# Sorted experts with 64-token slots, and a gather in rows, in a two-layer decoder kernel

## The chip, the cores and the metric

One core of one Trainium2 chip runs the whole kernel. The metric is the device time of one execution in microseconds. All arithmetic is float32; products whose operands are stored as fp32r run one matmul of 512 columns in about 0.23 us.

## What is computed

Two layers of a hybrid decoder over 256 tokens of width 1024. Layer 0 has two kinds of attention, an output projection, a layer norm, a dense SwiGLU feed-forward of 2816 columns and a layer norm. Layer 1 has an indexer-selected attention, an output projection, a layer norm, and then what this change is about, the top-2-of-8 experts:

```python
def moe_swiglu(x, router, w_gate, w_up, w_down):
    logits = (xt @ router).astype(f32)
    top_v, top_i = lax.top_k(logits, TOP_K)            # 2 of 8 experts
    gates = jax.nn.softmax(top_v, axis=-1)
    combine = jnp.sum(jax.nn.one_hot(top_i, N_EXPERTS) * gates[..., None], axis=1)
    for e in range(N_EXPERTS):
        y = y + combine[:, e:e + 1] * (silu(xt @ w_gate[e]) * (xt @ w_up[e])) @ w_down[e]
```

The result goes through one more residual sum and layer norm. 512 token-expert pairs are spread over eight experts, 64 on average.

## The kernel before

**Split products.** A float32 product is computed from high and low parts. ScalarE casts a tensor to fp32r (the high part, line 601, the helper `copy`), VectorE (DVE) subtracts the high part from the original (the low part, line 928, the helper `low`), and PE adds three products: high x high (L1442), high x low (L1443), low x high (L1444). The low part of a weight chunk overwrites the loaded chunk in place.

**The expert stage.** It takes the last 60% of the span. Each expert has room for CAP = 128 tokens. Its 2816 hidden columns are worked in NC = 11 chunks of 256. Per chunk, SP's queue loads 2 MB of gate and up weights (`gu`, four slots) and 1 MB of down weights (`dn`, four slots). ScalarE makes three high parts of 128x2048, DVE three low parts. PE forms gate and up side by side in one bank (`moe_up`: 8 k-steps x 3 matmuls of 512 columns, in two halves; the second half waits for the second low part), ScalarE takes Silu of the gate (L818), DVE multiplies by up (L1329, `hh`), PE turns the 128x256 result in two transposes (`moe_turn`, L1774), ScalarE and DVE make its high and low part (`hT_hi`, `hT_lo`), and PE adds the down products over all chunks in banks 4 and 5 (`moe_down`: 12 matmuls).

**Order.** Each engine runs a stream written out by hand, the same list of steps on PE, ScalarE and DVE. In step q (2 to 12), where q of 11 and 12 are chunks 0 and 1 of the next expert:

- PE: `moe_up(q)`, `moe_turn(q-1)`, `moe_down(q-2)`; the turns of the picks at q = 3, the gather of the next expert at q = 7, `scatter` at the end;
- ScalarE: `moe_hi_dn(q-1)`, `moe_hi_up(q+1, 0)`, `moe_hT_step(q-1)`, `moe_hi_up(q+1, 1)`, `moe_silu_step(q)`;
- DVE: `moe_lo_dn(q-1)`, `moe_lo_up(q+1, 0)`, `moe_hTl_step(q-1)`, `moe_lo_up(q+1, 1)`, `moe_h_step(q)`; `make_picks` for the next expert at q = 5, `take_ye` at q = 12, four `add_scattered` at the end.

The step list is a loop body on each engine (`Fori`) that runs for seven experts, and once more, shortened, for the last. SP issues loads in the same order, two chunks ahead.

**Gather and scatter.** `make_picks` (L1311) compares each token's rank in the expert with 0 to 127 and makes a 0/1 matrix `pick`. `gather` (L1792) multiplies x's high and low parts, 128 columns at a time, with `pick` as the moving operand: 8 blocks x 2 token tiles x 2 parts = 32 matmuls, which give the tokens transposed at once. ScalarE and DVE split the result (`xg_hi`, `xg_lo`). `scatter` (L1811, L1812) multiplies the expert's output (`ye_hi`, `ye_lo`) by the turned picks, and DVE adds it to y with the gate as factor (L1351). If an expert has over 128 tokens, a second pass over all eight runs.

## Time and profile before

| | us |
|---|---|
| median of 3 runs | 1361.49 (1351.61 to 1362.48) |
| the profiled execution | 1358.55 |
| its span | 1356.7 |
| PE busy in the span | 1269.5 (94%) |
| DVE busy | 964.2 (71%) |
| ScalarE busy | 743.2 (55%) |
| on the chain that ended last | PE 85%, DVE 8%, ScalarE 3% |

Durations of matmuls overlap in the profile, so the time that one takes in a stream is read from start to start. The same holds for VectorE, where an operation that waits for nothing starts a little before the end of the one ahead of it. Most of the span is a loop with a strict period, so one turn of it can be read for seven.

### The profile page before, as it was taken

How to read it: one execution, taken by the hardware profiler on the slowest of the kernel's cores; microseconds unless marked ns; L12 is line 12 of the kernel's file. 1: busy time of each engine (PE TensorE's matmuls, PEld its weight loads, DVE VectorE, ACT ScalarE, POOL GpSimd, SP SyncE). 2: the span in 40 equal slices, each digit the busy share in tenths (PEclk: the TensorE clock that was granted, in tenths of full speed). 3: DMA queues.
4: the chain of work that ended last, by engine and by line, in shares of the span. 5: the costliest groups of instructions: out<-in, count | busy, mean ns of one | idle time of the engine just before them, and what ended most of it. 6: DMA issues, size and time to landing. Idle time of an engine off the chain costs nothing.

```text
span 1356.7 us, 16742 instructions
## 1 busy us (share of the span) xinstructions
PE 1269.5 (94%) x6052; PEld 1042.7 (77%) x6052; DVE 964.2 (71%) x1109; ACT 743.2 (55%) x845; POOL 18.1 (1%) x16
## 2 busy tenths in 40 slices
PE   6989989999979887999999999999999999999993
PEld 5978778888767746788788787788787787787782
DVE  4445664444336535878978978978988988988984
ACT  3243334444302504767767767767767667667771
POOL 0000000000001300000000000000000000000000
PEclk9965799999979895999999999999999999999997
DMA  9350044656350321698798788789789779779760
GB/s 360 127 217 1 32 169 193 239 237 240 141 217 24 132 94 50 259 404 323 307 391 336 306 379 347 311 362 361 310 349 376 308 336 390 310 327 395 311 279 33
DMA packets 43935, 348.78 MB, mean 257 GB/s; under 512 B 5264, under 2 KB 11760, under 8 KB 18416
## 3 DMA queue, kind: packets, MB, share of 16 engines
q1 hardware_dynamic: 38592, 334.93, 61.3%
q10 hardware_dynamic: 5296, 13.24, 2.7%
q8 instruction: 28, 0.46, 0.1%
q14 instruction: 19, 0.16, 0.0%
HBM read 347.08 MB, written 1.07 MB: 257 GB/s over the span
## 4 chain that ended last, share of the span: by engine, by line
PE 85%; DVE 8%; ACT 3%; issue 3%; DMA 0%; DVEq 0%; ACTq 0%
PE ps L1442 23%; PE ps L1444 22%; PE ps L1443 22%; PE ps L1423 6%; PE ps L1542 2%; PE ps L1792 2%; PE ps L1516 2%; DVE gu_lo L928 2%; PE ps L1528 1%; PE ps L1774 1%; ACT moe_up_hi L601 1%; DVE W L1351 1%; DVE dn_lo L928 1%; ACT W L643 1%; PE ps L1430 1%
## 5 line engine op out<-in xcount | busy, mean ns | idle before, releaser
L928 DVE TENSOR_TENSOR gu_lo<-gu,moe_up_hi 128x2048 fp32r<-128x2048 f32 x176 | 402.6, 2288 | 70.0 <-ACT moe_up_hi L601 69.1
L601 ACT CAST moe_up_hi<-gu 128x2048 fp32r<-128x2048 f32 x176 | 336.5, 1913 | 0.0
L1442 PE MATMUL ps<-moe_up_hi,xg_hi 128*128 128x512 f32 x704 | 279.6, 397 | 13.0 <-DVE gu_lo L928 10.9
L1444 PE MATMUL ps<-moe_up_hi,xg_lo 128*128 128x512 f32 x704 | 275.6, 391 | 0.0
L1443 PE MATMUL ps<-gu_lo,xg_hi 128*128 128x512 f32 x704 | 275.1, 391 | 0.0
L928 DVE TENSOR_TENSOR dn_lo<-dn,moe_dn_hi 128x2048 fp32r<-128x2048 f32 x88 | 201.1, 2285 | 12.0 <-ACT moe_dn_hi L601 12.0
L601 ACT CAST hT_hi<-ps 128x256 fp32r<-128x256 f32 x110 | 41.0, 372 | 289.4 <-PE ps L1774 199.5
L601 ACT CAST moe_dn_hi<-dn 128x2048 fp32r<-128x2048 f32 x88 | 168.7, 1917 | 19.3 <-PE ps L1444 19.0
L1443 PE MATMUL ps<-dn_lo,hT_hi 128*128 128x512 f32 x440 | 172.1, 391 | 0.0
L1442 PEld LDWEIGHTS ps<-moe_up_hi,xg_hi 128*128 128x128 f32 x704 | 132.6, 188 | 51.3 <-DVE gu_lo L928 21.7
L1444 PEld LDWEIGHTS ps<-moe_up_hi,xg_lo 128*128 128x128 f32 x704 | 132.6, 188 | 28.5
L1443 PEld LDWEIGHTS ps<-gu_lo,xg_hi 128*128 128x128 f32 x704 | 132.9, 189 | 26.2
L1442 PE MATMUL ps<-moe_dn_hi,hT_hi 128*128 128x512 f32 x352 | 144.3, 410 | 1.7 <-DVE hT_lo L928 1.7
L1444 PE MATMUL ps<-moe_dn_hi,hT_lo 128*128 128x512 f32 x352 | 137.9, 392 | 0.0
L928 DVE TENSOR_TENSOR hT_lo<-ps,hT_hi 128x256 fp32r<-128x256 f32 x110 | 46.0, 418 | 87.8 <-ACT hT_hi L601 87.8
L1443 PEld LDWEIGHTS ps<-dn_lo,hT_hi 128*128 128x128 f32 x440 | 83.0, 189 | 14.5
L1444 PEld LDWEIGHTS ps<-moe_dn_hi,hT_lo 128*128 128x128 f32 x352 | 66.1, 188 | 14.2
L1442 PEld LDWEIGHTS ps<-moe_dn_hi,hT_hi 128*128 128x128 f32 x352 | 66.1, 188 | 13.7 <-DVE hT_lo L928 2.2
L1442 PE MATMUL ps<-ffn_up_hi,xT_hi 128*128 128x512 f32 x176 | 68.7, 391 | 2.3 <-DVE xT_lo L928 1.6
L1444 PE MATMUL ps<-ffn_up_hi,xT_lo 128*128 128x512 f32 x176 | 68.6, 390 | 0.0
L1443 PE MATMUL ps<-gu_lo,xT_hi 128*128 128x512 f32 x176 | 68.5, 389 | 0.0
L643 ACT ACTIVATE W<-W,small 128x128 f32<-128x128 f32 (+1 forms) x80 | 35.3, 443 | 53.2 <-DVE small L1003 53.1
(232 smaller groups left out, 1663.1 us busy)
## 6 DMA issues: line engine op xcount, KB each, us to landing
gu<-in_l_exp_gate_up SPq DMA_DIRECT2D x88, 2048.0 KB, 11.9
dn<-in_l_exp_down SPq DMA_DIRECT2D x88, 1024.0 KB, 12.0
gu<-in_l_ffn_gate_up SPq DMA_DIRECT2D x11, 2048.0 KB, 9.3
dn<-in_l_ffn_down SPq DMA_DIRECT2D x11, 1024.0 KB, 4.7
W<-in_l_w_out ACTq DMA_DIRECT2D x2, 4096.0 KB, 17.7
W<-in_l_w_in SPq DMA_DIRECT2D x4, 1608.0 KB, 13.0
W<-in_l_w_cols SPq DMA_DIRECT2D x5, 1024.0 KB, 12.8
gu<-in_l_cmpk_w SPq DMA_DIRECT2D x1, 2048.0 KB, 18.1
```

The costliest lines, as they stand in the source:

```text
L601: return nc.scalar.copy(dst, src)
L643: nc.scalar.activation(s_sb[:, i % 4, h, 0:wk], s_sb[:, i % 4, h, 0:wk], ACT.Exp, bias=neg[:, i % 2, h:h + 1], accum_out=sums[:, i % 4, h: ...
L928: return v.tensor_tensor(dst, src, hi.bitcast(F32), ALU.subtract)
L1351: v.scalar_tensor_tensor(out=dst, in0=ps[bank][:, :], scalar=comb[:, tt, col], in1=dst, op0=ALU.mult, op1=ALU.add).then_inc(y_added, 1)
L1423: last = mm(dst, lhsT(k), rhs(k), start=(k == 0), stop=(k == KD - 1))
L1430: last = nc.tensor.transpose(ps[2 * tt + r][:, k * P:(k + 1) * P], src[:, tt, (4 * r + k) * P:(4 * r + k + 1) * P], ident)
L1442: mm(dst, a_hi, b_hi, start=start, stop=False)
L1443: mm(dst, a_hi, b_lo, start=False, stop=False)
L1444: return mm(dst, a_lo, b_hi, start=False, stop=stop)
L1516: last = mm(ps[2 * (i % 2) + s // 2][:, (s % 2) * S:(s % 2) * S + wk], q, k, start=True, stop=True)
L1542: last = mm(ps[6][:, s * DH:(s + 1) * DH], pT[:, i % 2, s, kt, :], vv, start=(kt == 0), stop=(kt == qt))
L1792: last = mm(ps[6 + k // 4][:, (k % 4) * P:(k % 4 + 1) * P], src[:, tt, k * P:(k + 1) * P], pick[:, tt, :], start=(tt == 0 and src is xh), ...
```

## The change

- **Sorted slots.** A new routine on VectorE, `sort_slots` (13 small operations), orders the experts by their number of tokens, expert 0 always first, and writes gates, masks, ranks and the experts' numbers in that order. The first four slots (BIG) have room for 128 tokens, the last four (SMALL) for SCAP = 64. SP reads each next expert's number from SBUF and its loop is written out. A second pass runs if a big slot has over 128 tokens, or a small one over 64.
- **Small slots: high and low side by side.** The 64 tokens' high parts and their low parts are two halves of one stationary operand of 128 columns. Up: 8 x 2 matmuls in place of 8 x 3, down: 8 in place of 12. The result has the high rows' sums in partitions 0 to 63 and the low rows' in 64 to 127. ScalarE copies it out whole (`moe_raw_step`, 128x512), PE turns it in four transposes (`moe_turn2`), DVE adds the halves (`moe_sum_step`, a `tensor_reduce` over pairs of PSUM, 512 elements to 256), ScalarE takes Silu of 128 columns, and DVE does the multiply, the copy to the high part and the subtraction for the low part (`moe_hT2_step`), each waiting for the one before. The tokens need no split on DVE: the two halves come from picks of 192 columns, so that high rows land in the first 64 places and low rows in the last.
- **Gather in rows.** The picks are now stationary and x moves: 8 matmuls of 512 columns (`pick_rows`, at q = 7), a copy of each half by ScalarE and DVE (`take_rows`, at q = 8), and 8 transposes (`turn_rows`, at q = 9). This holds for big and small slots.
- The turned picks of a small slot are made by four plain float32 products with the identity in place of two transposes.

The diff, cut to its core:

```diff
+            def slot_id(slot):
+
+                return sp.value_load(slot_ids[0:1, slot:slot + 1], min_val=0, max_val=NE - 1)
+
             def expert(e, count, last, start=0):
 
+                following = None
                 for q in range(start, NC):
                     if q + 2 < NC:
                         load_up(e, count, q + 2)
                     elif not last:
-                        load_up(e + 1, count + 1, q + 2 - NC)
+                        if following is None:
+                            sp.wait_ge(route_done, 1)
+                            following = slot_id((count + 1) % NE)
+                        load_up(following, count + 1, q + 2 - NC)
                     load_down(e, count, q)
+                return following
 
...
+            def moe_raw_step(e, q):
+
+                c = q % NC
+                act.wait_ge(gu_used, NC * (e + 1) + q + 1)
+                wait_for_chunks(act, moe_t, moe_buffer_chunks(e, q))
+                copy(raw[:, c % 2, :], ps[3 if c == 0 else c % 2][:, :]).then_inc(moe_raw, 1)
+
+            def moe_silu2_step(e, q):
+
+                act.wait_ge(moe_sum, NC * e + (q + 1 - NC * BIG))
+                wait_for_chunks(act, moe_h, moe_buffer_chunks(e, q))
+                nc.scalar.activation(sg[:, q % NC % 2, 0:P], hh[:, q % NC % 2, 0:P], ACT.Silu).then_inc(moe_silu, 1)
+
             def moe_silu_step(e, q):
 
                 c = q % NC
@@ -825,6 +863,11 @@
                 copy(hTh[:, q % NC % 2, :, :], ps[2][:, 0:2 * P].rearrange("p (s q) -> p s q", s=2))\
                     .then_inc(moe_hTh, 1)
 
+            def take_rows(e):
+
+                act.wait_ge(rows_pe, e + 1)
+                copy(xg[:, 0:HALF], ps[6][:, :]).then_inc(rows_a, 1)
...
+            def take_xg2(e):
+
+                act.wait_ge(gathered, e + 1)
+                act.wait_ge(gu_used, NC * (e + 1))
+                copy(xgh[:, 0:4, :], ps[6][:, :].rearrange("p (k q) -> p k q", k=4)).then_inc(xg_a, 2)
...
+            def sort_slots():
+
+                key, pos, worst, late = perm[:, 576:584], perm[:, 584:592], perm[:, 592:595], perm[:, 600:608]
+                after = perm[:, 512:576].rearrange("p (a b) -> p a b", b=NE)
+                hot = perm[:, 608:672].rearrange("p (a b) -> p a b", b=NE)
+                found = perm[:, 0:512].rearrange("p (r a b) -> p r a b", a=NE, b=NE)
+                link(v.scalar_tensor_tensor(out=key, in0=route[:, 56:64], scalar=float(NE),
+                                            in1=iota_wide[:, SCAP - 1:SCAP - 1 + NE], op0=ALU.mult, op1=ALU.subtract))
+                link(v.tensor_tensor(after, rep(key, NE), rep_last(key, NE), ALU.is_gt))
+                link(v.tensor_reduce(pos, after, AX.X, ALU.add))
+                link(v.tensor_tensor(hot, rep(pos, NE), rep_last(iota[:, 0:NE], NE), ALU.is_equal))
+                rows = route[:, :].rearrange("p (r b) -> p r b", b=NE)
+                every = bass.AP(rows.tensor, rows.offset, [list(rows.ap[0]), [NE, NE], [0, NE], [1, NE]])
+                link(v.tensor_tensor(found, every, rep(hot, NE), ALU.mult))
+                link(v.tensor_reduce(slots[:, :].rearrange("p (r a) -> p r a", a=NE), found, AX.X, ALU.add))
+                note(copy(slot_ids[:, :], slots[:, 48:56]))
+                note(copy(worst[:, 0:2], slots[:, 56:58]))
+                note(v.tensor_scalar(worst[:, 2:3], slots[:, 56 + BIG:57 + BIG], float(CAP - SCAP), None, ALU.add))
+                late = late.rearrange("p (a b) -> p a b", a=TT)
+                link(v.tensor_scalar(late, rank_s[:, :, BIG:NE], float(SCAP), MOVED, ALU.is_ge, ALU.mult))
+                note(v.tensor_tensor(rank_s[:, :, BIG:NE], rank_s[:, :, BIG:NE], late, ALU.add))
+                link(v.tensor_reduce(cnt, worst, AX.X, ALU.max))
+                copy(overflow[:, :], cnt).then_inc(route_done, 1)
...
+            def moe_sum_step(e, q):
+
+                dve.wait_ge(moe_t, NC * e + q + 1)
+                turned = ps[2][:, :].rearrange("p (b u q) -> p b u q", b=4, u=2)
+                v.tensor_reduce(hh[:, q % NC % 2, :].rearrange("p (b q) -> p b q", b=4),
+                                turned.rearrange("p b u q -> p b q u"), AX.X, ALU.add).then_inc(moe_sum, 1)
+
+            def moe_hT2_step(e, q):
+
+                n = NC * e + q + 1
+                b = q % NC % 2
+                hT = hh[:, b, 0:P].rearrange("p (s q) -> p s q", s=2)
+                dve.wait_ge(moe_silu, n)
+                v.tensor_tensor(hh[:, b, 0:P], sg[:, b, 0:P], hh[:, b, P:2 * P], ALU.mult).then_inc(moe_h, 1)
+                dve.wait_ge(dn_used, NC + moe_buffer_chunks(e, q))
+                dve.wait_ge(moe_h, n)
+                copy(hTh[:, b, :, 0:SCAP], hT).then_inc(moe_hTh, 1)
+                dve.wait_ge(moe_hTh, n)
+                low(hTh[:, b, :, SCAP:CAP], hT, hTh[:, b, :, 0:SCAP]).then_inc(moe_hTl, 1)
+
+            def take_xg2(e):
+                dve.wait_ge(gathered, e + 1)
+                dve.wait_ge(gu_used, NC * (e + 1))
+                copy(xgh[:, 4:8, :], ps[7][:, :].rearrange("p (k q) -> p k q", k=4)).then_inc(xg_v, 2)
+
+            def take_rows(e):
+                dve.wait_ge(rows_pe, e + 1)
+                copy(xg[:, HALF:D], ps[7][:, :]).then_inc(rows_v, 1)
...
-            def expert(e, ex, base, last):
-
+            def expert(e, ex, own_small, next_small, last=False):
+
+                small = [own_small] * NC + [next_small] * 2
                 for q in range(2, NC + 2):
                     up, more = q < NC or not last, q < NC - 1 or not last
                     if q == NC + 1:
                         take_ye(e)
                     if up or q == NC:
                         moe_lo_dn(e, q - 1, last)
+                    if (up or q == NC) and small[q - 1]:
+                        moe_sum_step(e, q - 1)
                     if more:
                         moe_lo_up(e, q + 1, 0)
                     if up or q == NC:
-                        moe_hTl_step(e, q - 1)
+                        (moe_hT2_step if small[q - 1] else moe_hTl_step)(e, q - 1)
+                    if q == NC - 3 and not last:
+                        take_rows(e + 1)
                     if q == NC - 1 and not last:
-                        take_xg(e + 1)
+                        (take_xg2 if next_small else take_xg)(e + 1)
                     if more:
                         moe_lo_up(e, q + 1, 1)
-                    if up:
+                    if up and not small[q]:
                         moe_h_step(e, q)
                     if q == 5 and not last:
 
                         dve.wait_ge(pickT_pe, e + 1)
-                        make_picks(ex + 1, base)
+                        make_picks(ex + 1, next_small, rank_s, mask_s)
 
                 dve.wait_ge(y_added, 4 * e + 4)
                 add_scattered(e, ex)
 
...
-                with dve.Fori(0, NE - 1) as e:
-                    expert(e + first if n else e, e, base, False)
-                expert(first + NE - 1, NE - 1, base, True)
+                if n == 0:
+                    sort_slots()
+                    with dve.Fori(0, BIG - 1) as e:
+                        expert(e, e, False, False)
+                    expert(BIG - 1, BIG - 1, False, True)
+                    with dve.Fori(BIG, NE - 1) as e:
+                        expert(e, e, True, True)
+                    expert(NE - 1, NE - 1, True, True, last=True)
+                else:
...
+            def up_products2(dst, x_both, high, slot, need):
+
+                for h in range(2):
+                    pe.wait_ge(lo_made, need[h])
+                    for k in range(4 * h, 4 * h + 4):
+                        mm(dst, x_both(k), high[h][:, k % 4 * HALF:(k % 4 + 1) * HALF], start=(k == 0), stop=False)
+                        last = mm(dst, x_both(k), gu_lo[slot][:, k * HALF:(k + 1) * HALF], start=False,
+                                  stop=(k == KD - 1))
+                    last.then_inc(gu_used if h else gu_first_used, 1)
+
+            def down_products2(banks, buf, buf_dn, slot, first, final):
+                for s in range(2):
+                    for half in range(2):
+                        c = s * D + half * HALF
+                        mm(ps[banks + half][:, :], hTh[:, buf, s, :], dn_hi[1][:, buf_dn * DN + c:buf_dn * DN + c + HALF],
+                           start=(first and s == 0), stop=False)
+                        last = mm(ps[banks + half][:, :], hTh[:, buf, s, :], dn_lo[slot][:, c:c + HALF],
+                                  start=False, stop=(final and s == 1))
+                return last
+
...
+            def moe_turn2(e, q):
+
+                pe.wait_ge(moe_raw, NC * e + (q + 1 - NC * BIG))
+                pe.wait_ge(moe_hTl, NC * e + q)
+                for b in range(4):
+                    last = nc.tensor.transpose(ps[2][:, b * P:(b + 1) * P], raw[:, q % NC % 2, b * P:(b + 1) * P], ident)
+                last.then_inc(moe_t, 1)
...
-            def gather(e):
+                if small:
+                    done = down_products2(4, q % 2, q % 2, DN_SLOT[q], q == 0, q == NC - 1)
+                else:
+                    done = down_products(4, q % 2, 1, q % 2, DN_SLOT[q], q == 0, q == NC - 1)
+                done.then_inc(dn_used, 1)
+
+            def pick_rows(e, small):
 
                 pe.wait_ge(pick_made, 2 * e + 2)
-                for k in range(KD):
+                for half in range(2):
                     for tt in range(TT):
                         for src in (xh, xl):
-                            last = mm(ps[6 + k // 4][:, (k % 4) * P:(k % 4 + 1) * P],
-                                      src[:, tt, k * P:(k + 1) * P], pick[:, tt, :],
+                            first_slot = SCAP if src is xh else 0
+                            which = pick2[:, tt, first_slot:first_slot + CAP] if small else pick[:, tt, :]
+                            last = mm(ps[6 + half][:, :], which, src[:, tt, half * HALF:(half + 1) * HALF],
                                       start=(tt == 0 and src is xh), stop=(tt == TT - 1 and src is xl))
+                last.then_inc(rows_pe, 1)
+
+            def turn_rows(e):
+
+                pe.wait_ge(rows_a, e + 1)
+                pe.wait_ge(rows_v, e + 1)
+                for k in range(KD):
+                    last = nc.tensor.transpose(ps[6 + k // 4][:, (k % 4) * P:(k % 4 + 1) * P], xg[:, k * P:(k + 1) * P],
+                                               ident)
                 last.then_inc(gathered, 1)
+
+            def turn_picks2(e):
+
+                for tt in range(TT):
+                    dst = ps[3][:, tt * P:(tt + 1) * P]
+                    mm(dst, pick2[:, tt, SCAP:SCAP + CAP].bitcast(F32), ident, start=True, stop=False)
+                    last = mm(dst, pick2[:, tt, 0:CAP].bitcast(F32), ident, start=False, stop=True)
+                last.then_inc(pickT_pe, 1)
...
-            def expert(e, last):
+            def expert(e, own_small, next_small, last=False):
+                small = [own_small] * NC + [next_small] * 2
                 for q in range(2, NC + 2):
                     up = q < NC or not last
                     if q == NC + 1:
 
-                        moe_down(e, NC - 1, last)
+                        moe_down(e, NC - 1, last, own_small)
                     if q == NC and not last:
 
                         pe.wait_ge(xg_v, 2 * e + 4)
+                        if next_small:
+                            pe.wait_ge(xg_a, 2 * e + 4)
                         pe.wait_ge(pickT_a, e + 1)
                     if up:
-                        moe_up(e, q, [moe_up_part(e, q, h) for h in range(2)])
+                        moe_up(e, q, [moe_up_part(e, q, h) for h in range(2)], small[q])
                     if up or q == NC:
-                        moe_turn(e, q - 1)
+                        (moe_turn2 if small[q - 1] else moe_turn)(e, q - 1)
                     if q <= NC:
-                        moe_down(e, q - 2, last)
+                        moe_down(e, q - 2, last, own_small)
                     if q == 3:
-                        turn_picks(e)
+                        (turn_picks2 if own_small else turn_picks)(e)
                     if q == 7 and not last:
-                        gather(e + 1)
+                        pick_rows(e + 1, next_small)
+                    if q == 9 and not last:
+                        turn_rows(e + 1)
                 scatter(e)
 
```

## Rows read from the trace of the kernel before

**Rows 1.** windows (us, busy by engine, PEclk, DMA share, GB/s): one expert
```profile
631.00:731.70 100.70, 99.37 (x462) 81.14 (x461) 86.69 (x66) 70.05 (x61) 0.00 (x0) 1.00 0.84 344
```

**Rows 2.** PE's timeline (start us, us): a resumed chunk; turns of two chunks
```profile
656.02 0.50 PE L1442 MATMUL ps<-moe_up_hi,xg_hi 128*128 128x512 f32 x1 [1.33 <-DVE gu_lo L928]
656.36 0.39 PE L1443 MATMUL ps<-gu_lo,xg_hi 128*128 128x512 f32 x1
656.59 0.40 PE L1444 MATMUL ps<-moe_up_hi,xg_lo 128*128 128x512 f32 x1
...
888.46 0.38 PE L1774 MATMUL ps<-cst,W 128*128 128x128 f32 x2
...
896.87 0.38 PE L1774 MATMUL ps<-cst,W 128*128 128x128 f32 x2
```

**Rows 3.** PE's timeline: ends of the first gather and of a later one
```profile
522.42 0.45 PE L1792 MATMUL ps<-pick,x_hi 128*128 128x128 f32 x1 [1.33 <-DVE pick L1311]
...
529.06 0.41 PE L1792 MATMUL ps<-pick,x_lo 128*128 128x128 f32 x1
...
899.84 0.22 PE L1792 MATMUL ps<-pick,x_hi 128*128 128x128 f32 x1
...
903.36 0.45 PE L1442 MATMUL ps<-moe_up_hi,xg_hi 128*128 128x512 f32 x1
```

**Rows 4.** DVE's timeline: four adds to y, then long and short subtractions
```profile
648.84 2.72 DVE L1351 SCALAR_TENSOR_TENSOR W<-ps,route,W 128x512 f32<-128x512 f32 x4
...
653.68 2.29 DVE L928 TENSOR_TENSOR gu_lo<-gu,moe_up_hi 128x2048 fp32r<-128x2048 f32 x1
655.88 0.42 DVE L928 TENSOR_TENSOR hT_lo<-ps,hT_hi 128x256 fp32r<-128x256 f32 x1
656.22 2.28 DVE L928 TENSOR_TENSOR gu_lo<-gu,moe_up_hi 128x2048 fp32r<-128x2048 f32 x1
```

**Rows 5.** DVE's groups by form, whole span (busy us, mean ns)
```profile
L928 DVE TENSOR_TENSOR ye_lo<-ps,ye_hi 128x512 fp32r<-128x512 f32 x16 | 10.3, 686 | 12.5 <-ACT ye_hi L601 12.5
...
L940 DVE TENSOR_TENSOR dn<-dn,gu 128x120 f32<-128x120 f32 x8 | 2.5, 354 | 0.0
...
L922 DVE COPY gu<-gu 128x120 f32<-128x120 f32 x2 | 0.4, 222 | 0.1
...
L1292 DVE TENSOR_REDUCE route<-W 128x16 f32<-128x128 f32 x1 | 0.3, 286 | 0.0
L1067 DVE TENSOR_TENSOR gu<-gu 128x120 f32<-128x120 f32 x1 | 0.3, 284 | 0.0
```

**Rows 6.** timeline of all engines around the expert's output ye
```profile
638.42 1.07 ACT L601 CAST ye_hi<-ps 128x512 fp32r<-128x512 f32 x2 [3.01 <-PE ps L1444]
...
639.04 1.29 DVE L928 TENSOR_TENSOR ye_lo<-ps,ye_hi 128x512 fp32r<-128x512 f32 x2 [1.25 <-ACT ye_hi L601]
...
639.38 1.92 ACT L601 CAST moe_dn_hi<-dn 128x2048 fp32r<-128x2048 f32 x1
...
641.34 2.29 DVE L928 TENSOR_TENSOR dn_lo<-dn,moe_dn_hi 128x2048 fp32r<-128x2048 f32 x1 [1.01 <-ACT moe_dn_hi L601]
```

**Rows 7.** DVE's timeline in the routing: small operations, each waiting for the last
```profile
518.77 0.17 DVE L1296 TENSOR_TENSOR route<-route 128x16 f32<-128x16 f32 x1
518.97 0.17 DVE L1297 TENSOR_REDUCE W<-route 128x2 f32<-128x16 f32 x1
```

**Rows 8.** timeline in the first expert: a subtraction and its reader
```profile
555.08 2.29 DVE L928 TENSOR_TENSOR gu_lo<-gu,moe_up_hi 128x2048 fp32r<-128x2048 f32 x1 [0.49 <-ACT moe_up_hi L601]
...
558.15 0.39 PE L1442 MATMUL ps<-moe_up_hi,xg_hi 128*128 128x512 f32 x1
```

**Rows 9.** line L1311: register steps on DVE's queue (min/median/max ns)
```profile
L1311 DVEq FUSED_REGOPS  x14: 99/99/110, 581.0 to 1185.3; - x14
```

**Rows 10.** windows with an unsteady PE (columns as in rows 1)
```profile
440.00:450.00 10.00, 6.71 (x37) 5.34 (x36) 5.36 (x30) 6.45 (x33) 6.64 (x4) 0.69 0.94 379
...
545.00:548.00 3.00, 1.88 (x8) 1.58 (x9) 2.17 (x3) 2.97 (x4) 0.00 (x0) 1.00 0.96 344
```


## What the change will do to the time

> **What bounds the kernel now.** I read the page's busy shares, the windows per expert, the timelines of PE and DVE over one turn of the expert loop, and the groups by form for prices. In the expert stage one expert takes 100.7 us, PE is busy 99.4 of them, VectorE (DVE) 86.7, and the DMA share is 0.84 [rows 1]. So PE sets the pace there. A chunk is 36 matmuls of 512 columns, 0.227 us from start to start, and two turns: 8.41 us from one chunk's turns to the next's [rows 2]. Eleven chunks are 92.5 us; the other 8.2 us are the gather (32 matmuls of 128 columns, 3.52 us from the first to the product behind the last, 0.11 each [rows 3]), the turned picks, the scatter and a wait of 1.33 us.
>
> What the reader must see next is DVE. Back to back, its long subtractions start 2.20 us apart and its 256-column ones 0.34 [rows 4], so a chunk costs it 3 x 2.20 + 2 x 0.34 = 7.28 us against PE's 8.41. Only 1.13 us per chunk separate the two engines.
>
> **The change, part by part.**
>
> *Products of the small experts.* With high and low rows in one stationary operand, a product step is two matmuls and not three: 24 per chunk. PE then needs 24 x 0.227 + about 0.6 for four turns = 6.1 us, 2.3 less. If nothing else stood in the way, 44 chunks would give 101 us. But DVE keeps its three long subtractions, and more is added to it.
>
> *DVE in a small chunk.* Gone: h (0.34) and the low part (0.34). New: the add of the halves, 512 elements read from PSUM and 256 written. The trace has no reduce of this shape. The nearest rows are the 512-column subtraction on PSUM, 686 ns, and a reduce of 128 elements in groups of 8, 286 ns, the cost of a plain operation on 120 columns, 284 ns [rows 5]: groups cost nothing there. From below: 0.53 us, 686 less a fixed 150 ns (what the rows of about 128 and of 512 columns leave when extended to none). From above: if each of the 256 pairs cost one more element, 0.26 us more. I take 0.69, which is 0.60 from start to start behind a non-waiting neighbour (two ye_lo take 1.29 together [rows 6]).
> Then, on 128 columns, multiply, copy, subtract, each waiting for the one before. Dependent small operations of 0.17 us start 0.20 us apart [rows 7], so a wait adds 0.03 us and takes away the overlap of 0.08. Multiply 0.285 + 0.035, copy from SBUF 0.222 + 0.035 [rows 5], subtract 0.20 until the next starts: 0.78. Together DVE works 3 x 2.20 + 0.60 + 0.78 = 7.98 us per small chunk.
> The Trainium skill ("VectorE: DVE Perf Modes", section on the DRAIN one cannot avoid) says that a semaphore after each operation costs nothing over one after the last. By it the two waits would cost nothing and 44 chunks would be about 44 x 0.23 = 10 us cheaper. The trace disagrees: without waits the 0.42 us operation is followed after 0.34 [rows 4], with one the next waits until after the end [rows 7].
>
> *The wait that is added.* This decides. DVE's order is lo_dn(q-1), add(q-1), lo_up(q+1, first half), multiply/copy/subtract(q-1), lo_up(q+1, second half). The add waits for turn(q-1), which stands on PE behind the whole of up(q), and up(q)'s second half waits for the last DVE operation of the step before. Call that operation's end E. PE starts 0.05 us after it (653.68 + 2.29 against 656.02), the second matmul 0.34 later, then 0.23 each [rows 2, 4]: eight matmuls end at E + 2.00. Two turns show 0.38 us, and two more at the spacing of rows 3 make 0.60; a reader follows after 0.04. The add starts at E + 2.64, while lo_dn would let it start at E + 2.12: DVE stands still for 0.5 us in every chunk. Queued behind are all later subtractions, for which PE waits. The cycle: 2.64 + 0.60 + 2.20 + 0.78 + 2.28 = **8.50 us**, against 8.41 before. ScalarE is not in it: 3 x 1.92 [rows 6] + about 0.6 (raw, as one ye_hi) + 0.3 (Silu) = 6.7 us.
>
> *The rest of a small expert, per expert on DVE.* Picks 0.7, of which the wait at the add hides all but 0.2. Two plain copies of 512 for rows and gather, 0.60 each. The step with ye: the last down product starts when its low part is there, two casts (1.07) and two subtractions (1.29) follow, and lo_dn then waits for its cast as it does today (1.01 us [rows 6]); followed through, that step is 11.0 us long, 2.5 more than a normal one. The four adds to y (2.72 [rows 4]) hide the 0.5 us stall: 2.1. Sum 6.0. PE's gather, turns of picks (four plain fp32 products, under 2 us) and scatter fall into its idle 2.3 us per chunk. A small expert: 11 x 8.50 + 6.0 = 99.5 us, **1.2 less** than 100.7. Three such turns: -3.6. The last expert, worked through to the first ye_lo, is 83.5 against 83.65: 0.
>
> *Big experts.* Gather: 8 matmuls of 512 (1.82) and 8 turns (0.9) for 3.52, so -0.8 in each of four loops: -3.2. The new copies on DVE (0.6) lie under its 1.13 us of room. The two small chunks at the end of the fourth big expert: -1 (between 0 and -3.6, the PE time saved; DVE is the nearer limit).
>
> *Sorting.* 13 small operations in DVE's stream ahead of the first loop: two of 512 elements (0.72 each), three of 64 (about 0.25), the rest 0.1 to 0.2: 3.3 us. PE's next half chunk is ready there only 0.78 us early (555.08 + 2.29 against 558.15 [rows 8]); what is not covered is +2.5 us. SP's register loads sit on a queue that has long waits between loads and cost nothing; uncovered they would be under 1 us each, seven times.
>
> *First gather.* PE runs at half clock there: 32 x 0.214 = 6.8 us [rows 3] become 8 x 0.43 + 0.25 + 0.7 + 8 x 0.21 = 6.1 to 6.4: -0.4.
>
> Sum: -3.6 - 3.2 - 1 + 2.5 - 0.4 = **-5.7 us**, against this execution's 1358.55 (span 1356.7) 1352.9, against the median 1361.49 1355.8: **1356 us**. One per cent, 13.6 us, is about what a measurement of this kernel can tell from no change.
>
> **Rivals.**
> (a) *The forecast*: DVE and its round trip through PE take the place of PE at almost the same pace. 0.52.
> (b) *The add is dear or the chain is long*: slower. Place: each of 44 small chunks, since DVE is the cycle. One more element per pair makes 44 x 0.26 = +11 us, 1367; twice that, or beside it 0.2 us for the register steps ahead of the new waits (one takes 99 ns [rows 9]), 1375 to 1380. It is slower by over 1% from 0.45 us per chunk on. For: nothing shows pairs, and an addition in short pieces, 128x120, took 354 ns, and a plain operation of that size 284 [rows 5]. Against: the reduce in eights costs nothing extra. 0.24.
> (c) *The wait does not bind*, because the turns come out before lo_dn ends: DVE alone, 7.98 us per chunk, 44 x 0.52 = 23 us less: 1332. It is faster by over 1% once the stall is below 0.35 us. Against: eight matmuls alone are 1.8 us, the turns and two hand-overs 0.7. 0.12.
> (d) *PE's clock falls.* A small chunk leaves PE idle twice, about 1.4 and 0.95 us. At the lower of the two levels the eight matmuls and turns take some 2.3 us more, 10.8 us per chunk: if a third of the chunks go so, 44/3 x 2.3 = +34 us, 1389. Against: with PE busy 1.88 of 3 us the granted clock stayed 1.00; for: at 6.71 of 10 us it was 0.69 [rows 10]. 0.09. The Trainium skill ("TensorE: Matmul & The Clock Gate", section on the second failure mode of the HAM) says that short idles between groups of matmuls made the clock swing; the trace bears it out only in the one row.
> (e) *A second pass over all experts.* From the reference and its inputs the experts get 56, 63, 60, 76, 62, 73, 67, 55 tokens. Expert 0 stays first, so the small four are 63, 62, 60, 55, and 63 + 64 = 127 is just under the bound of 128. One token pair more would add about 8 x 100.7 us, over 2150. 0.01.
> The remaining 0.02: transfers, which in small chunks need the same rate as now.
>
> **How the numbers follow.** Faster by over 1%: all of (c) and 0.04 of (a). Slower: (d), (e), the rest, and two thirds of (b), 0.28. Within: 0.56. Low end 1338 takes in a stall under half as large; high end 1383 takes in (b) whole and a mild (d).
>
> **What the profile would show.** PE near 75% busy in the small experts and DVE above 90%; add rows of 0.69 us, each after an idle of about 0.5 us put down to PE's turns; 8.5 us per small chunk, 99 to 100 us per small expert, 99.9 per big one; granted clock 1.00 throughout. I am wrong if the adds are 0.9 us or more, if the clock in that stage is below 1, or if DVE shows no idle before the add.

## The result, and the profile after

The changed kernel takes 1365.93 us (median of 20 runs, 1356.02 to 1371.34), the kernel before 1359.37 on the same chip (20 runs): ratio 1.0052, 95% interval 1.0036 to 1.0069. It is half a per cent slower, where the forecast was 1356 and 0.4% faster. The profiled execution has a span of 1365.8 us against 1356.7.

The page of the kernel after, its busy shares, the granted clock in 40 slices and the chain that ended last:

```profile
PE 1189.9 (87%) x5508; PEld 953.0 (70%) x5508; DVE 998.6 (73%) x1214; ACT 746.7 (55%) x849; POOL 17.9 (1%) x16
...
PEclk9965899999989987999999999999999999999997
...
PE 65%; DVE 20%; issue 10%; ACT 4%; DVEq 0%; DMA 0%; ACTq 0%
```

On the chain PE falls from 85% to 65%, and DVE rises from 8% to 20%. Two windows, one over a big expert and one over a small one (from one add of the halves to the same add of the next expert), answer to [rows 1]:

```profile
661.50:761.30 99.80, 98.41 (x446) 79.97 (x445) 87.49 (x67) 70.41 (x61) 0.00 (x0) 1.00 0.85 349
961.96:1064.98 103.02, 79.70 (x341) 59.65 (x340) 93.69 (x87) 70.46 (x60) 0.00 (x0) 0.97 0.84 340
```

The big expert is 0.9 us shorter than the 100.70 of before, as forecast. The small expert is 103.0 us long, and the forecast was 99.5. In it PE is busy for 77% of the time, as expected, but the granted clock is 0.97 and not 1.00.

The start of the `ye_lo` row marks each expert once, so the distances of these eight rows give the expert stage without what lies ahead of it. The code ahead of the first of them is the same in all kernels but for the sort and two gathers (the first one, and expert 1's, which expert 0's loop makes), and still its length varies from one execution to the next: the first `ye_lo` starts at 632.2 in one kernel's trace and at 644.6 in another's. The distances are therefore the finer measure, and the table has those of all kernels (us, experts counted from 0, so column 1 runs from expert 0's `ye_lo` to expert 1's; experts 1 to 3 have big slots; 3 has two small chunks of the next expert at its end; 4 to 6 are small, 7 is the last). Big experts with the same code show 99.8 in some of these traces and 99.9 in others, so a difference of 0.15 us says nothing:

| kernel | 1 | 2 | 3 | 4 | 5 | 6 | 7 | first to last |
|---|---|---|---|---|---|---|---|---|
| before | 100.66 | 100.71 | 100.66 | 100.70 | 100.70 | 100.66 | 93.23 | 697.3 |
| after | 99.80 | 99.80 | 98.65 | 103.18 | 103.09 | 105.01 | 96.47 | 706.0 |
| rows_only | 99.93 | 99.93 | 99.93 | 99.93 | 99.94 | 99.93 | 93.42 | 693.0 |
| rows_sort | 99.75 | 99.78 | 99.76 | 99.74 | 99.75 | 99.75 | 93.21 | 691.7 |
| fill | 99.78 | 99.76 | 98.67 | 100.70 | 102.56 | 101.28 | 98.00 | 700.8 |
| fill3 | 99.92 | 99.96 | 98.78 | 100.50 | 100.46 | 100.46 | 96.54 | 696.6 |
| xg_early | 99.78 | 99.78 | 98.64 | 100.67 | 102.55 | 101.23 | 98.05 | 700.7 |
| turn_between | 99.78 | 99.79 | 98.64 | 96.17 | 96.18 | 96.18 | 92.06 | 678.8 |
| best | 99.92 | 99.94 | 98.79 | 95.88 | 94.76 | 94.76 | 91.06 | 675.1 |
| fold | 99.78 | 99.78 | 98.65 | 91.15 | 90.06 | 90.16 | 85.49 | 655.1 |
| fold_hoist | 99.93 | 99.96 | 98.80 | 90.23 | 88.79 | 88.78 | 84.40 | 650.9 |

From before to after the big experts give 3.8 us, the three small ones take 9.2, and the last takes 3.2: +8.7 of the span's +9.1.

Another +0.7 lies ahead of the first `ye_lo`, and it can be taken apart, since the two executions are in step where the routing starts (the copy of the routing columns stands at 521.20 before and at 521.16 after). DVE's multiply, before (L1329) and after (L1415), just ahead of the sort and five chunks behind it:

```profile
549.45 0.41 DVE L1329 TENSOR_TENSOR W<-kvbuf,ps 128x256 f32<-128x256 f32 x1
...
591.25 0.41 DVE L1329 TENSOR_TENSOR W<-kvbuf,ps 128x256 f32<-128x256 f32 x1
```

```profile
548.72 0.42 DVE L1415 TENSOR_TENSOR W<-kvbuf,ps 128x256 f32<-128x256 f32 x1
...
592.85 0.41 DVE L1415 TENSOR_TENSOR W<-kvbuf,ps 128x256 f32<-128x256 f32 x1
```

The first gather gives 0.7 us (549.45 to 548.72), the sort then takes 2.3 (0.7 early becomes 1.6 late), and expert 1's gather gives 0.9.

Next, one small chunk of the kernel after, in the timeline of PE and DVE (start us, us, and in brackets the idle time before it with what ended it):

```profile
965.63 2.29 DVE L989 TENSOR_TENSOR gu_lo<-gu,moe_up_hi 128x2048 fp32r<-128x2048 f32 x1
...
967.83 2.28 DVE L989 TENSOR_TENSOR dn_lo<-dn,moe_dn_hi 128x2048 fp32r<-128x2048 f32 x1
...
967.97 0.50 PE L1781 MATMUL ps<-moe_up_hi,xg_hi 128*128 128x512 f32 x1 [0.95 <-DVE gu_lo L989]
...
969.69 0.39 PE L1782 MATMUL ps<-gu_lo,xg_hi 128*128 128x512 f32 x1
...
969.93 0.60 PE L1944 MATMUL ps<-cst,raw 128*128 128x128 f32 x4
...
970.56 0.69 DVE L1422 TENSOR_REDUCE W<-ps 128x256 f32<-128x512 f32 x1 [0.45 <-PE ps L1944]
...
971.17 2.28 DVE L989 TENSOR_TENSOR gu_lo<-gu,moe_up_hi 128x2048 fp32r<-128x2048 f32 x1
...
973.37 0.29 DVE L1431 TENSOR_TENSOR W<-kvbuf,W 128x128 f32<-128x128 f32 x1
...
973.76 0.23 DVE L983 CAST hT_hi<-W 128x128 fp32r<-128x128 f32 x1
...
974.02 0.29 DVE L989 TENSOR_TENSOR hT_hi<-W,hT_hi 128x128 fp32r<-128x128 f32 x1
...
979.17 0.69 DVE L1422 TENSOR_REDUCE W<-ps 128x256 f32<-128x512 f32 x1 [0.45 <-PE ps L1944]
```

This is the round trip that the prediction worked out, and nearly to the digit. The subtraction of the step before ends at 967.92. PE's second half chunk starts 0.05 later, its eight products and four turns end 2.61 after the subtraction, and the add starts 2.64 after it, behind an idle of 0.45 us. The add takes 0.69 us and lets the next start after 0.61; the groups of the page's form give 690 ns for all 44. What differs stands behind the multiply: the cast follows 0.39 us after it starts, not 0.32. The chunk is 8.60 us and not 8.50.

Now the end of a small expert, where the new loss is. Rows of PE, DVE and ScalarE:

```profile
1026.47 0.68 DVE L983 CAST xg_hi<-ps 128x512 fp32r<-128x512 f32 x1
...
1027.28 0.68 PE L1781 MATMUL ps<-moe_up_hi,xg_hi 128*128 128x512 f32 x1 [2.67 <-DVE xg_hi L983]
...
1027.76 0.63 PE L1782 MATMUL ps<-gu_lo,xg_hi 128*128 128x512 f32 x1
...
1030.32 0.63 PE L1782 MATMUL ps<-gu_lo,xg_hi 128*128 128x512 f32 x1
...
1033.28 0.69 DVE L1422 TENSOR_REDUCE W<-ps 128x256 f32<-128x512 f32 x1 [1.73 <-PE ps L1944]
...
1036.74 0.29 DVE L989 TENSOR_TENSOR hT_hi<-W,hT_hi 128x128 fp32r<-128x128 f32 x1
...
1037.16 0.49 PE L1790 MATMUL ps<-moe_dn_hi,hT_hi 128*128 128x512 f32 x1 [2.07 <-DVE hT_hi L989]
...
1037.76 0.63 PE L1790 MATMUL ps<-moe_dn_hi,hT_hi 128*128 128x512 f32 x1
...
1040.56 1.08 ACT L626 CAST ye_hi<-ps 128x512 fp32r<-128x512 f32 x2 [3.97 <-PE ps L1792]
...
1041.18 1.29 DVE L989 TENSOR_TENSOR ye_lo<-ps,ye_hi 128x512 fp32r<-128x512 f32 x2 [1.95 <-ACT ye_hi L626]
```

PE's first product of the next expert waits until 1027.28, 2.67 us idle, because it needs `xg_hi`, and DVE copies its half of `xg_hi` only at 1026.47, behind `moe_hT2_step`. The eight products behind this gap are 0.43 us apart, so they run at 1.2 GHz, where those of the chunk above are 0.23 apart, at 2.4 GHz. The turns come late, and the add at 1033.28 has waited 1.73 us and not 0.45. A second gap of 2.07 us stands ahead of the last down product, which needs the low part of 1036.74. All but its first two products run at 0.43 too, `ye_hi` waits 3.97 us, and `ye_lo` on DVE 1.95. At these two places DVE loses about 1.3 us each. Nothing of that was in the prediction, which put PE's idle at about 1.4 and 0.95 us in every chunk.

The granted clock in windows of 10 us (columns as in rows 1) shows both places, and a third one, where PE stands 2.81 us while DVE does the four adds to y; it made expert 6 another 1.9 us longer:

```profile
1020.00:1030.00 10.00, 7.13 (x27) 5.47 (x28) 9.41 (x10) 7.59 (x7) 0.00 (x0) 0.87 0.96 373
1030.00:1040.00 10.00, 7.93 (x31) 6.04 (x30) 7.36 (x7) 2.77 (x4) 0.00 (x0) 0.84 0.97 396
1160.00:1170.00 10.00, 7.05 (x21) 5.18 (x22) 7.48 (x7) 6.20 (x5) 0.00 (x0) 0.70 0.65 267
```

At the third place the fall costs much only in expert 6. There it lands on the products of the chunk's second half (0.43 apart from 1165.47 on), and the add behind them waits 2.52 us. In the first small expert it lands on the first half (0.43 apart from 956.14 on), ahead of PE's next wait for DVE, and the add waits 0.61.

The last expert has such a place of its own, ahead of its last down product, and it was put at no cost in the prediction:

```profile
1341.41 0.78 PE L1790 MATMUL ps<-moe_dn_hi,hT_hi 128*128 128x512 f32 x1 [3.47 <-DVE hT_hi L989]
1341.99 0.63 PE L1792 MATMUL ps<-dn_lo,hT_hi 128*128 128x512 f32 x1
...
1345.13 1.07 ACT L626 CAST ye_hi<-ps 128x512 fp32r<-128x512 f32 x2 [4.76 <-PE ps L1792]
```

From the first of these eight products to `ye_hi` it is 3.72 us. In the kernel fill3 below, whose other small experts run the same eight products 0.23 us apart, it is 2.15 (1040.60 to 1042.75). The fall costs 1.6 us here.

### The profile page after: what moved, and what is told of

Same layout as the page of the kernel before. It is cut to its first block, busy times and chain, and to the rows that moved or that the text cites. A ratio compares the mean times of both kernels' runs of the same rounds, so it can differ in the third digit from the quotient of the medians.

```text
span 1365.8 us, 15667 instructions
## 1 busy us (share of the span) xinstructions
PE 1189.9 (87%) x5508; PEld 953.0 (70%) x5508; DVE 998.6 (73%) x1214; ACT 746.7 (55%) x849; POOL 17.9 (1%) x16
## 4 chain that ended last, share of the span: by engine, by line
PE 65%; DVE 20%; issue 10%; ACT 4%; DVEq 0%; DMA 0%; ACTq 0%
PE ps L1579 14%; PE ps L1581 14%; PE ps L1580 13%; DVE gu_lo L989 10%; PE ps L1560 6%; PE ps L1781 3%; PE ps L1782 3%; PE ps L1679 2%; PE ps L1653 2%; DVE dn_lo L989 2%; DVE W L1466 1%; PE ps L1665 1%; ACT moe_up_hi L626 1%; PE ps L1944 1%; DVE W L1422 1%
## 5 line engine op out<-in xcount | busy, mean ns | idle before, releaser
L1781 PE MATMUL ps<-moe_up_hi,xg_hi 128*128 128x512 f32 x352 | 152.1, 432 | 82.2 <-DVE gu_lo L989 74.1
L1781 PEld LDWEIGHTS ps<-moe_up_hi,xg_hi 128*128 128x128 f32 x352 | 70.0, 199 | 124.7 <-DVE gu_lo L989 101.8
L1579 PE MATMUL ps<-moe_up_hi,xg_hi 128*128 128x512 f32 x352 | 140.4, 399 | 10.2 <-DVE gu_lo L989 7.6
L1782 PE MATMUL ps<-gu_lo,xg_hi 128*128 128x512 f32 x352 | 144.0, 409 | 0.0
L1581 PE MATMUL ps<-moe_up_hi,xg_lo 128*128 128x512 f32 x352 | 138.3, 393 | 0.0
L1580 PE MATMUL ps<-gu_lo,xg_hi 128*128 128x512 f32 x352 | 138.2, 393 | 0.0
L626 ACT CAST hT_hi<-ps 128x256 fp32r<-128x256 f32 x66 | 24.6, 373 | 187.6 <-PE ps L1935 98.5
L1579 PEld LDWEIGHTS ps<-moe_up_hi,xg_hi 128*128 128x128 f32 x352 | 66.7, 190 | 29.1 <-DVE gu_lo L989 13.3
L1790 PE MATMUL ps<-moe_dn_hi,hT_hi 128*128 128x512 f32 x176 | 76.7, 436 | 10.1 <-DVE hT_hi L989 9.7
L1782 PEld LDWEIGHTS ps<-gu_lo,xg_hi 128*128 128x128 f32 x352 | 70.0, 199 | 13.5
L989 DVE TENSOR_TENSOR hT_lo<-ps,hT_hi 128x256 fp32r<-128x256 f32 x66 | 27.8, 421 | 70.3 <-ACT hT_hi L626 70.3
L849 ACT ACTIVATE kvbuf<-W 128x128 f32<-128x128 f32 x44 | 13.7, 311 | 117.2 <-DVE W L1422 117.2
L1581 PEld LDWEIGHTS ps<-moe_up_hi,xg_lo 128*128 128x128 f32 x352 | 66.6, 189 | 14.3
L1580 PEld LDWEIGHTS ps<-gu_lo,xg_hi 128*128 128x128 f32 x352 | 66.8, 190 | 13.3
L1579 PE MATMUL ps<-moe_dn_hi,hT_hi 128*128 128x512 f32 x176 | 72.3, 411 | 0.0
```

The source lines that it names most:

```text
L626: return nc.scalar.copy(dst, src)
L989: return v.tensor_tensor(dst, src, hi.bitcast(F32), ALU.subtract)
L1579: mm(dst, a_hi, b_hi, start=start, stop=False)
L1580: mm(dst, a_hi, b_lo, start=False, stop=False)
L1581: return mm(dst, a_lo, b_hi, start=False, stop=stop)
L1781: mm(dst, x_both(k), high[h][:, k % 4 * HALF:(k % 4 + 1) * HALF], start=(k == 0), stop=False)
```

## The experiments

The theory after the result: the big part went as forecast; a small expert is 3.5 us longer than forecast because (T1) the chunk is 0.10 longer, 1.1 us, and (T2) PE's clock falls in the gaps between experts, 2.5 us. The rivals: the gaps cost by themselves, whatever the clock; or the sorted slots and the gather in rows cost more than they seem to. All comparisons are with the kernel before on the same chip.

### The gather in rows alone, and with the sort (rows_only, rows_sort)

All eight experts big, in every engine's loop (DVE's shown); rows_only also leaves out the sort and SP's reads of expert numbers, and copies the routing columns as they are:

```diff
-                    with dve.Fori(0, BIG - 1) as e:
+                    with dve.Fori(0, NE - 1) as e:
                         expert(e, e, False, False)
-                    expert(BIG - 1, BIG - 1, False, True)
-                    with dve.Fori(BIG, NE - 1) as e:
-                        expert(e, e, True, True)
-                    expert(NE - 1, NE - 1, True, True, last=True)
+                    expert(NE - 1, NE - 1, False, False, last=True)
```

> Only the gather in rows; expert order as in the inputs, all slots of 128 tokens, three products everywhere. My theory (the small slots cost what the rest gains): an expert of the loop takes 99.8 us against 100.7 before, seven times, and the first gather gives 0.7, so 6 to 7 us faster than before, ratio 0.995. Rival (the gather's round trip through ScalarE and VectorE is exposed somewhere and makes the change slow): an expert takes 100.7 or more, ratio 1.000 or above.

> Gather in rows and the sorting of experts (with SP reading each number), but all slots with 128 tokens and three products. My theory: sorting costs 2.4 us once, SP's reads nothing, so the kernel is 4 to 5 us faster than before, ratio 0.9965, and the whole loss of the change against this one (some 11 us) is in the small slots. Rival (the sort and the written-out queue are what made the change slow): 5 us or more slower than before, ratio 1.004 or above.

Measured: rows_only 1353.44 us, ratio 0.996 (0.9935 to 0.9984); rows_sort 1354.65 us, ratio 0.997 (0.9954 to 0.9986). The distances are 99.93 and 99.75 in place of 100.7: the gather in rows gives 0.8 to 0.9 us per expert, as the step said. Between the two kernels lies 0.001 with intervals of 0.002 on either side, so the times can't price the sort. The traces can, by the multiply behind it, taken from the one ahead of it: rows_sort loses 2.3 us there, as the kernel after does, and rows_only nothing. The small slots are what makes the kernel slower: without them the rest of the change is 0.3% faster.

### Products that keep PE busy in the gaps (fill, fill3)

Both add products whose results nobody reads, ahead of a wait. fill puts eight ahead of the wait for `xg_hi` and four ahead of the last down product, but neither in the last expert; fill3 also puts ten ahead of chunk 3's products, in the third gap, and these in the last expert too:

```diff
+            def fill(bank, n):
+
+                for _ in range(n):
+                    mm(ps[bank][:, :], xh[:, 0, 0:P], xh[:, 1, 0:HALF], start=True, stop=True)
...
+                        if own_small and not last:
+                            fill(0, 4)
                         moe_down(e, NC - 1, last, own_small)
...
+                        if own_small:
+                            fill(1, 8)
                         pe.wait_ge(xg_v, 2 * e + 4)
...
+                    if q == 3 and own_small:
+                        fill(1, 10)
```

> The changed kernel, with PE given 8 and 4 products without use ahead of the two places of each small expert where it idles over 2 us (before the next expert's first chunk, and before the last down product). No wait is moved. My theory (idle PE lets its clock fall to 1.2 GHz, and PE is on the path in both places): granted clock 1.00 in the small experts, products behind the gaps 0.23 us apart and not 0.43, a small expert 100.3 us against 103.0, in all some 8 us faster than the changed kernel, ratio to before 0.999. Rival (the low clock there is harmless, because DVE's waits set the pace): a small expert stays at 103.0, ratio 1.005.

> The changed kernel with products without use in all three places of a small expert where PE idles over 2 us: 8 before the next expert's first chunk, 4 before the last down product, and 10 before chunk 3, where PE waits some 3 us while VectorE adds to y. My theory (a fall of PE's clock after each such gap is a cost of its own): granted clock 1.00 in all windows of the small experts, a small expert 100.3 to 100.5 us in each of the three turns against 103.0, ratio to before 0.999. Rival (VectorE's pace sets it whatever the clock): 103.0, ratio 1.005.

Measured: fill 1359.37 us, ratio 1.0007 (0.9974 to 1.0039); fill3 1359.50 us, ratio 1.0008 (0.9992 to 1.0025). A kernel with 22 more products in each of three small experts, and 10 more in the last, is 0.4% faster than the one without them, and the intervals of fill3 and of the kernel after lie apart. In fill the clock holds at the first two gaps, but now falls at the third, in the second, the third and the last small expert (their adds wait 2.53, 1.24 and 1.95 us). In fill3 the three take 100.50, 100.46 and 100.46. Its windows, against those of the kernel after above:

```profile
1020.00:1030.00 10.00, 8.80 (x44) 6.83 (x43) 9.41 (x8) 7.60 (x7) 0.00 (x0) 1.00 0.91 342
1030.00:1040.00 10.00, 8.56 (x38) 6.10 (x36) 9.31 (x11) 7.50 (x7) 0.00 (x0) 1.00 1.00 425
1160.00:1170.00 10.00, 8.50 (x42) 6.49 (x41) 9.42 (x8) 7.69 (x7) 0.00 (x0) 1.00 0.69 275
```

And two rows of its DVE timeline, which answer to 1033.28 and 1041.18 above:

```profile
1036.72 0.69 DVE L1422 TENSOR_REDUCE W<-ps 128x256 f32<-128x512 f32 x1 [0.45 <-PE ps L1944]
...
1043.37 1.29 DVE L989 TENSOR_TENSOR ye_lo<-ps,ye_hi 128x512 fp32r<-128x512 f32 x2 [0.70 <-ACT ye_hi L626]
```

The wait at the add is 0.45 as in every other chunk, and the one at `ye_lo` 0.70. No wait was moved, so the useful products still start behind the same copy and the same low part; the fall of the clock is what is gone. T2 is shown: it costs 2.6 us per small expert, and 4.5 where the fall delays an add at the third gap too. The rival is refused: the gaps by themselves leave a wait of 0.70 us ahead of `ye_lo` and nothing else. The clock is not at 1.00 in every window of fill3: products behind 1151.27 are 0.43 us apart once more, on a chunk's first half, and the add behind them waits 0.45 all the same.

### An earlier copy of the next tokens (xg_early)

```diff
                         moe_sum_step(e, q - 1)
+                    if q == NC - 1 and own_small and not last:
+                        take_xg2(e + 1)
```

(and the later call only after a big expert)

> The changed kernel with VectorE's copy of the next expert's gathered columns put right behind the add of the halves, one long subtraction earlier. My theory (the gap of 2.67 us before the next expert's first chunk is this copy's place in the stream, and it lets PE's clock fall): the gap is 1.5 to 1.8 us, the eight products behind it are 0.23 us apart, the add of the last chunk waits 0.45 us and not 1.73, a small expert 101.7 us against 103.0, ratio to before 1.002. Rival (the gap comes from the turns of the gathered rows on PE or from ScalarE's copy): gap and add unchanged, ratio 1.005.

Measured: 1363.73 us, ratio 1.0038 (1.0020 to 1.0056); against the kernel after an improvement of 0.0014, with overlapping intervals. The distances tell more: 100.67, 102.55, 101.23 and 98.05, nearly those of fill. The first gap is 1.73 us in place of 2.67, and the products behind it are 0.23 apart. At the second, still 2.07 us, the clock no longer falls either, but at the third it does, as in fill, and delays an add in three experts. The first of the adds that pay for it:

```profile
1066.45 0.69 DVE L1422 TENSOR_REDUCE W<-ps 128x256 f32<-128x512 f32 x1 [2.53 <-PE ps L1946]
```

The eight products of the second half ran 0.43 apart, so the turns behind them were late. With one gap shortened, the fall that costs time came at another place.

### The turns between the halves of the next product (turn_between), and with both early steps (best)

The add waits for turns that stand on PE behind all of `moe_up(q)`. Here they stand between its halves, where PE is idle anyway:

```diff
                 for h in range(2):
+                    if h and between is not None:
+                        between()
...
-                        moe_up(e, q, [moe_up_part(e, q, h) for h in range(2)], small[q])
+                        moe_up(e, q, [moe_up_part(e, q, h) for h in range(2)], small[q],
+                               (lambda: moe_turn2(e, q - 1)) if inside else None)
```

best adds xg_early's edit, and puts the last chunk's `moe_hT2_step` right behind its add.

> The changed kernel, with PE's four turns of a small chunk put between the two halves of the next up product, that is ahead of the wait for the second low part. My theory (DVE's add waits in every small chunk for a turn that stands behind up(q)): the idle of 0.45 us before the add goes, a plain small chunk takes 8.15 us and not 8.60, a small expert 3 us less, in all 11 to 13 us faster than the changed kernel, ratio 0.996. Rival (DMA or ScalarE is the bound right behind, as the loads already fill 1.00 of some windows): the chunk stays above 8.5 us, ratio 1.004.

> Three moves together: PE's turns between the halves of the next up product, the copy of the gathered columns early, and the last chunk's multiply, copy and subtraction right behind its add. My theory: against the kernel with the turns alone (small expert 96.2 us) the waits around ye (0.69 and 1.00 us) go and a wait for Silu of 0.4 comes, 95 us, no window with a low clock, some 4 us faster than that kernel, ratio to before 0.982. Rival (these places are hidden once the turns are moved, VectorE being the bound): 96.2, ratio 0.985.

Measured: turn_between 1338.63 us, ratio 0.9851 (0.9815 to 0.9888); best 1339.08 us, ratio 0.984 (0.979 to 0.989). DVE's timeline of turn_between over one small chunk:

```profile
953.65 0.68 DVE L1422 TENSOR_REDUCE W<-ps 128x256 f32<-128x512 f32 x1
...
954.25 2.28 DVE L989 TENSOR_TENSOR gu_lo<-gu,moe_up_hi 128x2048 fp32r<-128x2048 f32 x1
...
956.45 0.28 DVE L1431 TENSOR_TENSOR W<-kvbuf,W 128x128 f32<-128x128 f32 x1
...
957.31 2.28 DVE L989 TENSOR_TENSOR gu_lo<-gu,moe_up_hi 128x2048 fp32r<-128x2048 f32 x1
...
959.52 2.28 DVE L989 TENSOR_TENSOR dn_lo<-dn,moe_dn_hi 128x2048 fp32r<-128x2048 f32 x1
...
961.72 0.68 DVE L1422 TENSOR_REDUCE W<-ps 128x256 f32<-128x512 f32 x1
```

No row has an idle in brackets. The chunk is 8.07 us: DVE alone, which the prediction had put at 7.98. The small expert is 96.2 us, 7 less than in the kernel after, where 3 were expected. Against fill3, where no fall of the clock delays an add, it is 4.3 less: 8 x 0.54, the eight chunks of an expert whose add waits. Some windows of turn_between still show a clock of 0.83 (1010 to 1020, 1110 to 1120), but the adds there wait for nothing: eight products at 1.2 GHz end 1.6 us late, and the turns now have more room than that. This is why the edit gave 7 us per small expert and not only the stall: the falls no longer hold up DVE. The two further edits of best shorten the small experts by another 0.3 to 1.4 us in the trace; the times don't tell the two kernels apart.

### Turns and add in one product (fold)

On top of turn_between: each of the four transposes becomes a plain float32 product with a 128x64 matrix of two identities on top of each other. It turns the block and adds its halves in PE's accumulator. DVE's add is gone; Silu and the multiply read PSUM.

```diff
+    c[:, C_HALVES:C_HALVES + SCAP] = i[:, None] % SCAP == np.arange(SCAP)[None, :]
...
-                    last = nc.tensor.transpose(ps[2][:, b * P:(b + 1) * P], raw[:, q % NC % 2, b * P:(b + 1) * P], ident)
+                    last = mm(ps[2][:, b * SCAP:(b + 1) * SCAP], raw[:, q % NC % 2, b * P:(b + 1) * P], halves,
+                              start=True, stop=True)
...
-                    if (up or q == NC) and small[q - 1]:
-                        moe_sum_step(e, q - 1)
```

> PE's turns between the halves as before, and the add of the halves taken from VectorE: PE turns and adds in one plain float32 product of each 128x128 block with a 128x64 matrix of two identities; Silu and the multiply then read PSUM. My theory (with the round trip gone the small chunk is VectorE's own work, 8.06 us): it loses the add's 0.60 us, 7.45 us per small chunk, a small expert 89 to 90 us, ratio to before 0.966. Rival (the loads are the bound just below: 3.1 MB per chunk at the 0.43 MB per us that full windows show is 7.3 us, and with bursts more): chunks stay near 8 us, VectorE waits for ScalarE and ScalarE for DMA, ratio 0.98.

Measured: 1310.60 us, ratio 0.9666 (0.9622 to 0.9709). It beats both kernels. The timeline of one small chunk (eight PE instructions, 1.00 us, take the place of four turns of 0.60):

```profile
1050.09 1.00 PE L1946 MATMUL ps<-cst,raw 128*128 128x64 f32 x8
1050.93 2.29 DVE L991 TENSOR_TENSOR dn_lo<-dn,moe_dn_hi 128x2048 fp32r<-128x2048 f32 x1
...
1053.13 2.28 DVE L991 TENSOR_TENSOR gu_lo<-gu,moe_up_hi 128x2048 fp32r<-128x2048 f32 x1
...
1055.34 0.28 DVE L1433 TENSOR_TENSOR W<-kvbuf,ps 128x128 f32<-128x128 f32 x1
...
1058.39 2.28 DVE L991 TENSOR_TENSOR dn_lo<-dn,moe_dn_hi 128x2048 fp32r<-128x2048 f32 x1
```

The chunk is 7.46 us, 0.61 less than in turn_between, which is the add's share of DVE's time. DVE is busy 257.9 of the 270 us from 940 to 1210, and the mean DMA share there is 0.93, at 382 GB/s. In one chunk of the first small expert a cast waits 3.82 us for its weights (at 974.94), and the subtraction behind it 1.52 (at 976.88). The transfers look like the next bound; no run tests it.

### One wait moved ahead of the multiply (fold_hoist)

The cast behind the multiply has two waits in front of it; the first, for a free buffer, is moved ahead of the multiply:

```diff
+                dve.wait_ge(dn_used, NC + moe_buffer_chunks(e, q))
                 dve.wait_ge(moe_silu, n)
                 v.tensor_tensor(hh[:, b, 0:P], sg[:, b, 0:P], ps[2][:, P:2 * P], ALU.mult).then_inc(moe_h, 1)
-                dve.wait_ge(dn_used, NC + moe_buffer_chunks(e, q))
                 dve.wait_ge(moe_h, n)
```

> Base: the kernel with the turns and the add in one product, whose small chunk is 7.46 us, all of it VectorE: 3 x 2.20 + 0.38 (multiply to cast) + 0.27 (cast to subtraction) + 0.21. The cast has two waits ahead of it, the subtraction one; between the end of the multiply and the cast lie 0.10 us, between the cast and the subtraction 0.03. One edit: the cast's first wait, for a free buffer, is moved ahead of the multiply, which follows a subtraction of 2.28 us. Theory: each wait instruction ahead of a short dependent operation takes some 0.07 us of its own, and behind a long operation it is hidden. Then the cast starts 0.31 after the multiply, the small chunk is 7.39, 44 of them 3 us less: span about 1306, ratio 0.964. Rival: the 0.10 us belongs to the multiply (it reads PSUM and another engine's result), not to the second wait; then the cast still starts 0.38 behind it, the chunk stays 7.46 and the ratio 0.967. Second rival: the wait now costs ahead of the multiply, which starts 2.27 after the subtraction ahead of it and not 2.20; chunk 7.46 again, with the other spacing.

Measured: 1316.66 us, ratio 0.9715 (0.9669 to 0.9761), with an interval that overlaps fold's. DVE's timeline:

```profile
1053.20 2.29 DVE L991 TENSOR_TENSOR dn_lo<-dn,moe_dn_hi 128x2048 fp32r<-128x2048 f32 x1
1055.40 2.29 DVE L991 TENSOR_TENSOR gu_lo<-gu,moe_up_hi 128x2048 fp32r<-128x2048 f32 x1
1057.61 0.28 DVE L1434 TENSOR_TENSOR W<-kvbuf,ps 128x128 f32<-128x128 f32 x1
1057.92 0.23 DVE L985 CAST hT_hi<-W 128x128 fp32r<-128x128 f32 x1
...
1060.60 2.29 DVE L991 TENSOR_TENSOR dn_lo<-dn,moe_dn_hi 128x2048 fp32r<-128x2048 f32 x1
```

The cast now starts 0.31 us behind the multiply, and the multiply still 2.21 behind the subtraction ahead of it. The chunk is 7.40 us, and two of the three small experts take 88.8 us in place of 90.1. Of these 1.3 us the edit gives 0.7 to 0.8, 0.07 at each of eleven multiplies; the rest is a late cast of down weights, for which DVE waits 0.54 us in fold's trace and not in this one. The mechanism is shown, the gain in the whole time is not: this execution reached its first `ye_lo` at 644.6, fold's at 634.3, and 10 us of difference in unchanged code hide 4 us in the stage. fold's 0.9666 stands as the best time.

## Why the prediction was wrong

By its own steps, with the distances of the table:

- **Big experts, -0.8 each, -1 at the end of the fourth: right.** Measured 99.80 and 98.65 against 100.7, -3.8 in three; rows_only and rows_sort show it alone.
- **Sort +2.5, first gather -0.4: right, within 0.3.** The sort's operations run from 549.05 to 552.3, the forecast 3.3 us, of which 2.3 are not covered; the first gather gives 0.7. With the 0.9 of expert 1's gather this is the +0.7 ahead of the first `ye_lo`.
- **The add, 0.69 us, 0.60 to its neighbour: right** (690 ns, 0.61). Rival (b) falls with its first half, the dear add; of its second, the long chain, 0.1 us per chunk was true.
- **The wait at the add, the term that "decides": right.** The add starts 2.64 us after E as worked out, and DVE idles 0.45 us, forecast 0.5. turn_between shows that this wait costs 0.54 a chunk. Rival (c) is refused for this kernel, and what it would have given came true once the turns stood elsewhere: it said 1332, turn_between has 1338.63.
- **"Multiply 0.285 + 0.035": the chunk's mis-sized term.** It measured 0.39 until the cast starts. The working took one handover for each dependent operation, but this one has two waits ahead of it, and fold_hoist shows that the second costs 0.07 us. Together with 0.01 at three other terms this makes 8.60 in place of 8.50, 1.1 us per small expert.
- **"PE's gather, turns of picks and scatter fall into its idle 2.3 us per chunk", and the clock at 1.00: the step that failed.** The prediction counted the copy of `xg_hi` as 0.60 us of DVE's time and hid it, but did not ask who waits for it. It treated PE's idle as the same in every chunk, and weighed rival (d) by that idle (1.4 and 0.95 us), which in truth leaves the clock at 1.00. Between two experts the idle is 2.67 and 2.07 us, and there the clock falls. The "ye step, 2.5 longer" was followed with products 0.23 us apart and an add behind the usual 0.5; measured are 0.43 and 1.73. fill3 prices it: 103.1 against 100.5 us. Where no fall delays DVE, the small expert is 1.0 above the forecast 99.5, about the chunk's 1.1.
- **Last expert, 0: wrong, and half of it by the same step.** It is 3.2 us longer, and 3.3 in fill3, which puts nothing ahead of the last down product there. From the four adds to its `ye_lo` it takes 86.1 us against 83.4, and the forecast had 83.5. 1.6 is the clock: in both kernels those eight products run 0.43 us apart behind an idle of 3.47 and 3.48 us. 0.6 lies between the `ye_lo` ahead and the four adds to y behind it (10.37 us against 9.80), which the forecast counts with the expert ahead, and about 0.9 is the chunk's 0.1.

The sum of -5.7 thus becomes: ahead of the first `ye_lo` +0.7; big experts -3.8; small experts -3.6 + 3 x 1.1 + 3 x 2.6 + 1.9 (the third gap's fall) = +9.4, measured +9.2; last expert +3.2. The direction was lost by rival (d)'s mechanism at two or three places per small expert and one in the last, not in a third of the chunks, and at a third of its price (11.3 us against 34). By this sum the change would have been about 2 us faster than before without them. The sign for it, a clock below 1 in that stage, was among those that the prediction named.

The Trainium skill ("TensorE: Matmul & The Clock Gate", section on the second failure mode of the HAM) says that short idles between groups of matmuls make the clock swing between its two levels; the traces here agree, with products 0.43 us apart behind gaps of 2.67 and 2.07 us, and they add that in the rows of an ordinary chunk, with idles of 0.95 and 1.13 us, products stayed 0.23 apart. The Trainium skill ("VectorE: DVE Perf Modes", section on the DRAIN one cannot avoid) says that a semaphore after each operation costs nothing over one after the last. No pair of runs here compares just these two. What fold and fold_hoist compare is a second wait against one, and ahead of a short operation it costs: the multiply and its cast are 0.38 us apart with two waits between them, 0.31 with one.

## What to carry to other kernels

When PE stops being the bound, look for its longest idle and for who ends it, not at the mean idle: the clock can fall behind one gap, and a product that then comes late is paid for at the next wait. A hand-over between engines that stands behind a block of other work costs every round; moving it between the halves of that block was worth 2% of the whole time here. And a transpose followed by an add of two halves can be one product with stacked identities, here in plain float32.

## What the runs showed that was not expected

- A gap of 2.67 us in PE's work was followed at once by eight products at 1.2 GHz, one of 2.07 by two near full rate and then seven at half. The same gap of 2.07 did nothing in xg_early. Gaps of 2.81 to 2.88 at the third place cost a late add in one expert of after and in three of fill and xg_early each, and behind two of the four in after no product ran slow. So no length of a single gap tells it here; what does is open.
- Where a fall lands decides what it costs: 0.2 us or nothing where PE has time left ahead of the second half (behind 956.14 in after, 1151.27 in fill3), 1.3 us on a first half that is late already (1027.28), 2 us on a second half and its turns (1165.47).
- Adding 22 unused products to a small expert made it 2.6 to 4.5 us shorter.
- One more wait instruction ahead of a short dependent operation on DVE cost 0.07 us; ahead of an operation that follows one of 2.28 us it cost nothing.
- What lies ahead of the first `ye_lo` took from 632 to 645 us, and the granted clock in one stretch of it, 100 to 200 us, was 0.84 in turn_between and 0.71 in fold_hoist.
